# Sample state products from stacked key and value parts, two short passes each, three banks in turn

## The chip, the cores and the metric

The kernel is one program on one NeuronCore of a Trainium2 chip. Its engines run side by side and meet at semaphores: TensorE (PE; its weight loads are PEld), VectorE (DVE), ScalarE (ACT), GpSimd (POOL) and SyncE (SP, which here only issues transfers). ScalarE issues transfers too, on a queue of its own. The metric is the device time of one execution in microseconds; lower is better.

## The reference

The model is one layer of a hybrid decoder: convolution heads and retention heads from one input projection, one output projection, experts, an embedding gate. 512 prompt tokens and 8 sample batches of 8 tokens go through it. The change touches one line of it, the new retention state of the sample batches:

```python
    def step(r, blk):
        qc, kc, vc = blk
        s = jnp.einsum('nhid,nhjd->nhij', qc, kc) * dmat
        o = (jnp.einsum('nhij,nhje->nhie', s, vc)
             + jnp.einsum('nhid,nhde->nhie', qc, r) * xi[:, :, None])
        r = r * gc[:, None, None] + jnp.einsum('nhjd,nhje->nhde', kc * zeta[:, :, None], vc)
        return r, o
```

For a sample batch there is one such step, with 8 keys and values, and `r` starts from a state that is given. All is float32.

## The kernel before

The 576 tokens are five tiles: four of 128 prompt tokens (0 to 3) and one with the 64 sample tokens (4). Each engine has a program of its own, written by hand in the order in which it runs; a wait holds everything behind it on that engine. Weights come in slots of 1 MB, `ring`. Most matmuls split their float32 operands in a high part (a ScalarE copy into the type `fp32r`) and a low part (what is left, by VectorE or POOL) and add the products of parts, each in one short pass; a matmul on plain float32 takes several passes.

The stage in question lies between the input projection and the experts. PE runs the retention of tiles 0 to 3, the tiles of the output projection (`w_out_part(c, i)`, column block c, tile i) with blocks 12 and 13, `retention_out(4)`, `gated_T(4)`, then `sample_states((0, 1))`, the sample tile of blocks 12 and 13, `sample_states((2, 3))`, two transposes, and blocks 14 and 15 with the transposes of the second norm, `h2_T(i)`, and the router between them.

`sample_states` makes eight products n, two for each of four heads h (a = 0, 1 is the half with four batches). The eight batches share one product: the left side is the head's 64 decayed keys `kz`, the right side its 64 values laid out eight times and masked (`vmask`), so that the batch b's columns hold only the rows of its own tokens. The mask of an even head is made by POOL (`vm_done`), of an odd head by VectorE (`vm2_done`); each is a value row times `row8`, 1024 columns. The products go to banks 6 and 4 in turn; VectorE adds each to the decayed state in `states` (L1330, `rs_upd`). When all eight are in, ScalarE issues the norm vector `pbc` (0.5 MB) and the store of the states (2 MB, in rows of 512 bytes). The normed rows `h2[i]` lie where `states` lies (both in `front`), so VectorE's `norm2(0)` waits for that store (`rs_out`, L1352), and PE's `h2_T(0)` for `norm2(0)`.

SP's queue at this place: the rows of x for the residual, `ple_w` (1 MB, L489, after `o_done` 5, the end of `retention_out(4)`), then gate and up weights of expert 0 as slots 0 and 1 come free, then the others. `ple_w` lies on `qTs`, `qTx`, `kTs` and `Sm`; it is read by `ple_tile`, after the router's first tiles.

Of the kernel before, what the change touches and what calls it, by code (L numbers as in the profile page):

```python
# [29 lines left out]
P = 128  # L30
# [6 lines left out]
TT = 5  # L37
# [36 lines left out]
def constants():  # L74
# [22 lines left out]
    put("eye8", np.broadcast_to(np.eye(NB).reshape(1, -1), (P, NB * NB)))  # L97
    put("row8", (s[:, None] // NL == np.arange(NB)[None, :]))
    inv = (10000.0 ** (-np.arange(64, dtype=np.float64) / 64)).astype(np.float32)
# [26 lines left out]
def build(nc, ins, outs):  # L126
# [8 lines left out]
    with ExitStack() as ctx:  # L135
# [23 lines left out]
        down_hi = place("down_high", [P, CHUNK])  # L159
        uext = sb("uext", [P, CT, HIST + SEQ])  # L160
        sext = sb("sext", [P, CT, NB, HIST + NL])
        cv_r = place("cv_parts", [P, CHUNK])
        cv = sb("cv", [P, CT * T])
# [63 lines left out]
        qmask = flat_u[:, 0:NH * NB * NS].rearrange("p (h b t) -> p h b t", h=NH, b=NB)  # L227
        vmask = [t.rearrange("p (b e) -> p b e", b=NB) for t in (flat_s[0:NS, 0:NB * HD], cv[0:NS, 5 * PLE:5 * PLE + NB * HD])]
        pT = flat_u[:, 0:2 * T].rearrange("p (k t) -> p k t", k=2)
# [74 lines left out]
        def pair(b):  # L304
# [10 lines left out]
            xn_done zeroed dve_order pool_order pT_sb ple_sq ple_var ple_std ple_sb logit_sb gexp_done  # L315
            picks_done one_hot idx_done  xt_sb sil_done hid_done hT_ev y_ready zero_x cur_done
            pool_codes ticks first_in x2_low0 out_act ov_load ov_gather ov_cur zs_sum st_sb zg_sb sg_raw sg_sum
# [76 lines left out]
        def p_bank(i):  # L394

            return bank[7 if i < TT - 1 else 4]

        def columns(n):

            return ((0, 512), (512, D)) if n < TT - 1 else ((0, 512), (512, 768), (768, D))  # L400
# [39 lines left out]
        def gate_high(c):  # L440

            return (cat_r[:, CHUNK:2 * CHUNK], cv_r[:, :], ring_r[:, 4, :], ring_r[:, 5, :])[c]

# [5 lines left out]
        def _(sp):  # L449
# [34 lines left out]
            for i in range(TT):  # L484
                sp.wait_ge(S["og_done"], i + 1)
                sp.dma_start(z[0:rows(i), i, 0:2, :].rearrange("p a n -> p (a n)"), x_rows(i)).then_inc(x_in[i], 16)
            sp.wait_ge(S["o_done"], TT)
            sp.wait_ge(S["p_in"], 16 * TT)
# [66 lines left out]
        def _(pe):  # L555
# [204 lines left out]
            def sample_states(heads):  # L760
                for n in range(2 * heads[0], 2 * heads[-1] + 2):
                    h, a = n // 2, n % 2
                    pe.wait_ge(S["vm_done" if h % 2 == 0 else "vm2_done"], h // 2 + 1)
                    if n == 0:
                        pe.wait_ge(S["r_upd"], 1 + NH * (TT - 2))
                    if n >= 2:
                        pe.wait_ge(S["rs_upd"], n - 1)
                    mm(bank[(6, 4)[n % 2]][:, :], kz[0:NS, h * HD:(h + 1) * HD], vmask[h % 2][:, 4 * a:4 * a + 4, :],
                       True, True).then_inc(S["kvs_done"], 1)

# [321 lines left out]
        def _(dve):  # L1092
# [158 lines left out]
            def v_masks(h):  # L1251
                if h > 1:
                    dve.wait_ge(S["kvs_done"], 2 * h - 2)
                V.tensor_tensor(vmask[1], bc(z[0:NS, TT - 1, 2, h * HD:(h + 1) * HD], 1, NB),
                                bc(C("row8", NS), 2, HD), ALU.mult).then_inc(S["vm2_done"], 1)

            for i in range(TT):
# [22 lines left out]
                if i == 3:  # L1280
                    dve.wait_ge(S["cdone"], CT)
                    dve.wait_ge(S["zs_sum"], 6)
                    v_masks(1)
                    dve.wait_ge(S["hT_sb"], 2 * TT + 1)
                    V.tensor_tensor(cat_lo[:, 0:CT, 0:SEQ], catT[:, 0:CT, 0:SEQ], conv_hi[:, :, 0:SEQ].bitcast(F32),
                                    ALU.subtract).then_inc(S["hlo_sb"], 1)
                if i == TT - 1:
                    for t in range(1, TT - 1):
                        heads_low(t)
                    for t in range(TT - 1):  # L1290
                        add_x(12, t)
# [20 lines left out]
                for h in range(NH):  # L1312
                    V.tensor_scalar(z[0:r, i, 0, h * HD:(h + 1) * HD], bank[5][0:r, h * HD:(h + 1) * HD],  # L1313
                                    mv[0:r, h, 0:1], grs[0:r, h:h + 1], ALU.subtract, ALU.mult).then_inc(S["on_done"], 1)

            for i in range(TT - 1):
                add_x(13, i)
            dve.wait_ge(S["st_sb"], 2)
            V.tensor_tensor(stacks[0][:, :, 1, :], catT[:, 0:CT, SEQ:T], stacks[0][:, :, 0, :].bitcast(F32), ALU.subtract)
            for n in range(2 * NH):  # L1320
# [5 lines left out]
                if n == 1:  # L1326
# [3 lines left out]
                V.scalar_tensor_tensor(st, st, float(np.exp(NL * np.log(GAMMA[h]))),  # L1330
                                       bank[(6, 4)[n % 2]][:, :].rearrange("p (b e) -> p b e", b=4), ALU.mult,
                                       ALU.add).then_inc(S["rs_upd"], 1)
# [345 lines left out]
        def _(act):  # L1678
# [117 lines left out]
            for i in range(TT):  # L1796
# [23 lines left out]
                if i == TT - 2:  # L1820
                    w_high(12)
                if i == TT - 1:
                    heads_high(1)
                    w_high(13)
# [3 lines left out]
            heads_high(TT - 2)  # L1828
            A.activation(stacks[0][:, :, 0, :], catT[:, 0:CT, SEQ:T], ACT.Copy).then_inc(S["st_sb"], 1)
            act.wait_ge(S["zs_sum"], 8)  # L1830
            A.activation(z[0:NS, TT - 1, 3, :], z[0:NS, TT - 1, 3, :], ACT.Silu).then_inc(S["zg_sb"], 1)
# [249 lines left out]
        def _(pool):  # L2081
# [88 lines left out]
            def v_masks(h):  # L2170
                if h:
                    pool.wait_ge(S["kvs_done"], 2 * h - 2)
                else:
                    pool.wait_ge(S["zs_sum"], 6)
                G.tensor_tensor(vmask[0], bc(z[0:NS, TT - 1, 2, h * HD:(h + 1) * HD], 1, NB),
                                bc(C("row8", NS), 2, HD), ALU.mult).then_inc(S["vm_done"], 1)

# [5 lines left out]
            for i in range(TT):  # L2183
                r = rows(i)
                if i == TT - 1:
# [8 lines left out]
                    w_low(13)  # L2194
                if i == 1:
                    v_masks(0)
# [143 lines left out]
```

## Time and profile before

| | us |
|---|---|
| median of 3 runs (710.62 to 712.16) | 711.6 |
| the profiled execution | 710.11 |
| its span | 708.3 |
| PE busy in the span | 679.8 (96%) |
| VectorE / ScalarE / POOL busy | 564.3 / 401.3 / 273.2 |
| mean granted TensorE clock | 0.992 |

The profile is one execution. A timeline row gives start, duration, engine, line, operation, what it writes and reads, and how many instructions are merged; in brackets stands the idle time ahead of it and what ended that.
### The profile page before, as it was taken

The numbers are of one execution on the slowest core, as the hardware profiler recorded it, in microseconds if no ns is written. First come the engines' busy times: TensorE is split into PE (matmuls) and PEld (weight loads), VectorE is DVE, ScalarE is ACT, GpSimd is POOL, SyncE is SP. The second block draws the span as 40 slices with busy tenths as digits, with TensorE's granted clock in tenths as the row PEclk, the third lists the DMA queues.
The fourth block names the chain that finished last, engine by engine and source line by source line (L and its number), as shares of the span: only waits on it lengthen the run. The fifth ranks groups of instructions, "written<-read, shape, count | busy, mean of one in ns | idle before, by whom it ended". The sixth has DMA issues, their size and how long they took to land.

```text
span 708.3 us, 13342 instructions
## 1 busy us (share of the span) xinstructions
PE 679.8 (96%) x4892; PEld 623.1 (88%) x4892; DVE 564.3 (80%) x814; ACT 401.3 (57%) x539; POOL 273.2 (39%) x233
## 2 busy tenths in 40 slices
PE   7999999998999999979999999999999999998995
PEld 5999999998989889738999999999999999976884
DVE  4599999986782443658888998888898988968785
ACT  6431322334451222577888888888888988852222
POOL 1151497789346220023434444444444444210101
PEclk9999999999999999999999999999999999999998
DMA  9551421220057282716899899999999999675211
GB/s 293 187 149 38 142 93 60 83 97 12 1 171 235 82 260 91 284 38 219 321 343 351 333 353 352 353 358 364 392 369 381 369 370 365 234 289 190 75 60 59
DMA packets 51438, 156.14 MB, mean 220 GB/s; under 512 B 8842, under 2 KB 30538, under 8 KB 38331
## 3 DMA queue, kind: packets, MB, share of 16 engines
q1 hardware_dynamic: 35905, 133.97, 52.5%
q10 hardware_dynamic: 9346, 12.13, 5.2%
q0 software_dynamic: 6144, 9.45, 4.0%
q8 instruction: 28, 0.46, 0.2%
q14 instruction: 15, 0.12, 0.0%
HBM read 149.83 MB, written 17.59 MB: 236 GB/s over the span
## 4 chain that ended last, share of the span: by engine, by line
PE 74%; DVE 8%; POOL 5%; issue 5%; DMA 4%; ACT 2%; ACTq 0%; SPq 0%; POOLq 0%; DVEq 0%
PE bank L557 67%; PE bank L561 6%; DMA out<-front 1%; DMA ring<-in_w_in 1%; DVE front L1619 1%; POOL uext L2117 1%; DVE front L1620 1%; DMA uext<-expert_rows 1%; DVE z L1313 1%; DVE front L1646 1%; POOL z L2205 1%; POOL grs L2198 1%; POOL uext L2116 1%; ACT front L2027 1%; DVE z L1454 1%
## 5 line engine op out<-in xcount | busy, mean ns | idle before, releaser
L557 PE MATMUL bank<-ring_parts,hT_high 128*128 128x256 f32 (+1 forms) x1260 | 184.4, 289 | 0.1
L557 PEld LDWEIGHTS bank<-ring_parts,hT_high 128*128 128x128 f32 x1260 | 165.3, 189 | 4.1 <-DVE ring_parts L1219 0.3
L1342 DVE TENSOR_TENSOR ring_parts<-ring,catT_parts 128x2048 fp32r<-128x2048 f32 x64 | 146.0, 2281 | 1.0 <-ACT catT_parts L1874 1.0
L557 PE MATMUL bank<-catT_parts,hT_high 128*128 128x256 f32 (+1 forms) x1042 | 140.3, 285 | 1.7 <-issue 0.8
L557 PEld LDWEIGHTS bank<-catT_parts,hT_high 128*128 128x128 f32 x1042 | 128.9, 189 | 2.9 <-issue 1.0
L1874 ACT ACTIVATE catT_parts<-ring 128x2048 fp32r<-128x2048 f32 x64 | 123.6, 1931 | 5.4 <-PE bank L557 4.5
L1487 DVE TENSOR_TENSOR ring_parts<-ring,down_high 128x2048 fp32r<-128x2048 f32 x31 | 71.2, 2295 | 25.4 <-ACT down_high L1964 14.1
L1188 DVE SCALAR_TENSOR_TENSOR bank<-uext,cpar,bank 128x512 f32<-128x512 f32 x116 | 86.8, 749 | 0.0
L2261 POOL DMA_INDIRECT expert_rows<-front,cur_code x32 | 31.4, 983 | 130.7 <-issue 111.9
L2097 POOL TENSOR_TENSOR ring_parts<-ring,ring_parts 128x2048 fp32r<-128x2048 f32 x11 | 50.7, 4607 | 58.7 <-ACT ring_parts L1695 58.7
L557 PE MATMUL bank<-down_high,cv_parts 128*128 128x512 f32 x248 | 65.1, 404 | 0.0
L1946 ACT ACTIVATE front<-bank 128x512 f32<-128x512 f32 x64 | 34.9, 596 | 52.8 <-PE bank L557 52.8
L1964 ACT ACTIVATE down_high<-ring 128x2048 fp32r<-128x2048 f32 x31 | 59.8, 1928 | 0.0
L557 PEld LDWEIGHTS bank<-down_high,cv_parts 128*128 128x128 f32 x248 | 44.3, 189 | 8.3
L1695 ACT ACTIVATE ring_parts<-ring 128x2048 fp32r<-128x2048 f32 x15 | 28.6, 1910 | 30.7 <-PE bank L557 30.7
L1762 ACT ACTIVATE z<-bank 128x256 f32<-128x256 f32 x32 | 12.4, 386 | 58.6 <-PE bank L557 58.5
L1466 DVE TENSOR_TENSOR hT_high<-bank,hT_high 128x512 fp32r<-128x512 f32 x64 | 41.2, 685 | 3.5 <-ACT hT_high L1924 2.8
L557 PE MATMUL bank<-hT_high,ring_parts 128*128 128x320 f32 (+1 forms) x256 | 38.1, 300 | 3.1 <-POOL ring_parts L2129 2.4
L557 PEld LDWEIGHTS bank<-hT_high,ring_parts 128*128 128x128 f32 x256 | 35.8, 192 | 3.4 <-issue 2.6
L557 PE MATMUL bank<-ring_parts,hT_low 128*128 128x256 f32 x256 | 35.7, 282 | 0.0
L557 PE MATMUL bank<-ring_parts,catT_parts 128*128 128x256 f32 x224 | 33.2, 282 | 1.3 <-DVE catT_parts L1248 1.3
L1924 ACT ACTIVATE hT_high<-bank 128x512 fp32r<-128x512 f32 x63 | 34.3, 606 | 0.3 <-PE bank L561 0.3
(304 smaller groups left out, 1160.5 us busy)
## 6 DMA issues: line engine op xcount, KB each, us to landing
ring<-in_w_expert_gate SPq DMA_DIRECT2D x32, 1024.0 KB
ring<-in_w_expert_up SPq DMA_DIRECT2D x32, 1024.0 KB
ring<-in_w_expert_down SPq DMA_DIRECT2D x32, 1024.0 KB
ring<-in_w_in SPq DMA_DIRECT2D x12, 1024.0 KB
ring<-in_w_out SPq DMA_DIRECT2D x4, 1024.0 KB
ring<-in_w_ple_gate SPq DMA_DIRECT2D x4, 1024.0 KB
catT<-in_x_prompt SPq DMA_DIRECT2D x4, 512.0 KB, 5.2
z<-in_x_prompt SPq DMA_DIRECT2D x4, 512.0 KB, 6.8
```

The costliest lines, as they stand in the source:

```text
L557: return nc.tensor.matmul(out, lhsT, rhs, start=start, stop=stop, skip_group_check=True)
L561: return nc.tensor.transpose(out, in_, ident[0:k, 0:k])
L1188: V.scalar_tensor_tensor(out, uext[:, c, t:t + SEQ], tap, bank[7][:, :], ALU.mult, ALU.add).then_inc(S["convp"], 1)
L1342: V.tensor_tensor(ring_r[:, 3 * par + m, :], ring[:, 3 * par + m, :], cat_r[:, m * CHUNK:(m + 1) * CHUNK].bitcast(F32), ALU.subtract).then ...
L1466: m = V.tensor_tensor(XT_lo[:, par, 4 * a:4 * a + 4, :], bank[2 + a][:, :].rearrange("p (k s) -> p k s", k=4), XT_hi[:, par, 4 * a:4 * a + ...
L1487: V.tensor_tensor(ring_r[:, 3 * par + 2, :], ring[:, 3 * par + 2, :], down_hi[:, :].bitcast(F32), ALU.subtract).then_inc(S["dn_lo"], 1)
L1874: A.activation(cat_r[:, m * CHUNK:(m + 1) * CHUNK], ring[:, s, :], ACT.Copy).then_inc(S["w_hi"], 1)
L1924: A.activation(XT_hi[:, par, 4 * a:4 * a + 4, :], bank[2 + a][:, :].rearrange("p (k s) -> p k s", k=4), ACT.Copy).then_inc(S["xt_sb"], 1)
L1946: A.activation(yout[:, par, a * 512:(a + 1) * 512], bank[5 + a][:, :], ACT.Copy).then_inc(S["y_ready"], 1)
L1964: A.activation(down_hi[:, :], ring[:, 3 * par + 2, :], ACT.Copy).then_inc(S["dn_hi"], 1)
L2097: G.tensor_tensor(ring_r[:, c % 4, :], ring[:, c % 4, :], ring_r[:, 4 + c % 2, :].bitcast(F32), ALU.subtract).then_inc(S["w_lo"], 1)
L2261: G.indirect_dma_start(moe_d, bass.IndirectOffsetOnAxis(ap=cur_code[0:r, par:par + 1], axis=0), yout[0:r, par, :], None, bounds_check=2 * ...
```

## The change

The eight products now read stacked parts. Rows 0 to 63 and 64 to 127 of `k_high` both hold the high part of the keys (two ScalarE copies); `v_parts` holds the values' high part in its upper rows (ScalarE) and the low part in its lower rows (VectorE). One pass over 128 rows gives high times high plus high times low; a second pass over 64 rows adds `k_low` (VectorE) times the high values. The masks take 128 rows. The products go to banks 6, 4 and 5 in turn.

`k_high` lies on `qTs` and `k_low` on `qTx`. `ple_w` lands there, so its load now waits for the eighth product (`kvs_done` 8). VectorE's first mask moves from tile 3 to tile 4, POOL's first mask from tile 1 to behind `w_low(13)`.

```diff
-    put("row8", (s[:, None] // NL == np.arange(NB)[None, :]))
+    put("row8", (p[:, None] % NS // NL == np.arange(NB)[None, :]))
...
+        sext_r = place("sample_parts", [P, NB * HD])
...
-        vmask = [t.rearrange("p (b e) -> p b e", b=NB) for t in (flat_s[0:NS, 0:NB * HD], cv[0:NS, 5 * PLE:5 * PLE + NB * HD])]
+        vmask = [t.rearrange("p (b e) -> p b e", b=NB) for t in (sext_r[:, :], cv_r[:, 5 * PLE:5 * PLE + NB * HD])]
+        flat_low = x2_lo[:, :, :, :].rearrange("p a k t -> p (a k t)")
+        k_high, k_low, v_parts = flat_low[:, D:D + 512], flat_low[0:NS, D + 512:2 * D], front_r[:, 4 * D:4 * D + 512]
...
+        def state_bank(n):
+            return bank[(6, 4, 5)[n % 3]][:, :]
...
@@ SP @@
-            sp.wait_ge(S["o_done"], TT)
+            sp.wait_ge(S["kvs_done"], 2 * NH)
             sp.wait_ge(S["p_in"], 16 * TT)
             sp.dma_start(ple_w[:, :], w_ple[0].rearrange("(p k) n -> p (k n)", k=2)).then_inc(S["p_in"], 16)
...
@@ PE, sample_states @@
                     if n == 0:
                         pe.wait_ge(S["r_upd"], 1 + NH * (TT - 2))
-                    if n >= 2:
-                        pe.wait_ge(S["rs_upd"], n - 1)
-                    mm(bank[(6, 4)[n % 2]][:, :], kz[0:NS, h * HD:(h + 1) * HD], vmask[h % 2][:, 4 * a:4 * a + 4, :],
-                       True, True).then_inc(S["kvs_done"], 1)
+                        pe.wait_ge(S["on_done"], NH * TT)
+                        pe.wait_ge(S["k_parts"], 3)
+                    if n >= 3:
+                        pe.wait_ge(S["rs_upd"], n - 2)
+                    out, v = state_bank(n), vmask[h % 2][:, 4 * a:4 * a + 4, :]
+                    mm(out, k_high[:, h * HD:(h + 1) * HD], v, True, False)
+                    mm(out, k_low[:, h * HD:(h + 1) * HD], v[0:NS], False, True).then_inc(S["kvs_done"], 1)
...
@@ DVE @@
-                V.tensor_tensor(vmask[1], bc(z[0:NS, TT - 1, 2, h * HD:(h + 1) * HD], 1, NB),
-                                bc(C("row8", NS), 2, HD), ALU.mult).then_inc(S["vm2_done"], 1)
+                V.tensor_tensor(vmask[1], bc(v_parts[:, h * HD:(h + 1) * HD].bitcast(F32), 1, NB),
+                                bc(C("row8"), 2, HD), ALU.mult).then_inc(S["vm2_done"], 1)
...
                 if i == 3:
                     dve.wait_ge(S["cdone"], CT)
-                    dve.wait_ge(S["zs_sum"], 6)
-                    v_masks(1)
...
                     for t in range(1, TT - 1):
                         heads_low(t)
+                    dve.wait_ge(S["v_parts"], 1)
+                    V.tensor_tensor(v_parts[NS:P, :], z[0:NS, TT - 1, 2, :], v_parts[0:NS, :].bitcast(F32),
+                                    ALU.subtract).then_inc(S["v_parts"], 1)
+                    dve.wait_ge(S["v_parts"], 2)
+                    v_masks(1)
...
+            dve.wait_ge(S["k_parts"], 2)
+            dve.wait_ge(S["qm_done"], NH)
+            V.tensor_tensor(k_low, kz[0:NS, :], k_high[0:NS, :].bitcast(F32), ALU.subtract).then_inc(S["k_parts"], 1)
             for i in range(TT - 1):
                 add_x(13, i)
...
@@ ACT @@
                 if i == TT - 1:
+                    act.wait_ge(S["z_done"], 8 * TT)
+                    A.activation(v_parts[0:NS, :], z[0:NS, TT - 1, 2, :], ACT.Copy).then_inc(S["v_parts"], 1)
                     heads_high(1)
...
+            act.wait_ge(S["kz_done"], TT)
+            act.wait_ge(S["s_done"], TT)
+            act.wait_ge(S["qTx_sb"], TT)
+            for at in (0, NS):
+                A.activation(k_high[at:at + NS, :], kz[0:NS, :], ACT.Copy).then_inc(S["k_parts"], 1)
...
@@ POOL @@
                     w_low(13)
-                if i == 1:
                     v_masks(0)
```

On SP's queue the six loads around `ple_w` stood so before:

```order
L489 DMA ple_weights<-in_w_ple 128x2048 [waits p_in,o_done]
L453 DMA ring<-in_w_expert_gate 128x2048 [waits wo_done]
L453 DMA ring<-in_w_expert_up 128x2048 [waits wo_done]
L453 DMA ring<-in_w_expert_down 128x2048 [waits wo_done]
L453 DMA ring<-in_w_expert_up 128x2048
L453 DMA ring<-in_w_expert_gate 128x2048 [waits wo_done]
```

and stand so now:

```order
L496 DMA ple_weights<-in_w_ple 128x2048 [waits p_in,kvs_done]
L460 DMA ring<-in_w_expert_gate 128x2048 [waits wo_done]
L460 DMA ring<-in_w_expert_up 128x2048 [waits wo_done]
L460 DMA ring<-in_w_expert_down 128x2048 [waits wo_done]
L460 DMA ring<-in_w_expert_up 128x2048
L460 DMA ring<-in_w_expert_gate 128x2048 [waits wo_done]
```

The order is the same; the first load waits for another engine's later count, and all behind it wait with it.

On PE the first group of products (heads 0 and 1), between `gated_T(4)` and the sample tile of block 12, was this; `sext` and `cv` are the two masks:

```order
L561 MATMUL bank<-const,z 128x64 [waits oT_sb,og_done]
L561 MATMUL bank<-const,z 128x64 x3
L557 MATMUL bank<-sext,kz 128x512 [waits r_upd,vm_done]
L557 MATMUL bank<-sext,kz 128x512 [waits vm_done]
L557 MATMUL bank<-cv,kz 128x512 [waits rs_upd,vm2_done] x2
L557 MATMUL bank<-ring_parts,catT_parts 128x256 [waits hlo_sb,x1_sum]
```

and is this now (`sample_parts` and `cv_parts` are the masks, `x2T_low_parts` the keys' parts):

```order
L568 MATMUL bank<-const,z 128x64 [waits oT_sb,og_done]
L568 MATMUL bank<-const,z 128x64 x3
L564 MATMUL bank<-sample_parts,x2T_low_parts 128x512 [waits on_done,k_parts,r_upd,vm_done]
L564 MATMUL bank<-sample_parts,x2T_low_parts 128x512
L564 MATMUL bank<-sample_parts,x2T_low_parts 128x512 [waits vm_done]
L564 MATMUL bank<-sample_parts,x2T_low_parts 128x512
L564 MATMUL bank<-cv_parts,x2T_low_parts 128x512 [waits vm2_done]
L564 MATMUL bank<-cv_parts,x2T_low_parts 128x512
L564 MATMUL bank<-cv_parts,x2T_low_parts 128x512 [waits rs_upd,vm2_done]
L564 MATMUL bank<-cv_parts,x2T_low_parts 128x512
L564 MATMUL bank<-ring_parts,catT_parts 128x256 [waits hlo_sb,x1_sum]
```

Each product is two instructions instead of one, and the first eviction is waited for at the fourth product instead of the third.

## Rows read from the trace of the kernel before

**Rows 1.** The page, part 4: the chain's shares of the span, by engine.
```profile
PE 74%; DVE 8%; POOL 5%; issue 5%; DMA 4%; ACT 2%; ACTq 0%; SPq 0%; POOLq 0%; DVEq 0%
```

**Rows 2.** The chain in order of time: start us, us, what; 252 to 265.
```profile
252.31 0.70 DVE front L1330
...
253.42 9.95 DMA out<-front
...
263.49 1.29 DVE front L1353
```

**Rows 3.** Timeline of PE: start us, us, engine, line, operation, count, [idle, releaser].
```profile
200.76 1.06 PE L557 MATMUL bank<-z,kz 128*128 128x128 f32 x8
...
211.43 1.22 PE L557 MATMUL bank<-ring_parts,catT_parts 128*128 128x256 f32 x8 [1.17 <-DVE catT_parts L1248]
...
219.63 1.96 PE L557 MATMUL bank<-front,uext 128*64 128x128 f32 x16
...
240.46 1.93 PE L557 MATMUL bank<-sext,kz 64*128 64x512 f32 x4
...
250.33 1.95 PE L557 MATMUL bank<-cv,kz 64*128 64x512 f32 x4
...
264.83 1.16 PE L561 MATMUL bank<-const,front 128*128 128x128 f32 x8 [0.55 <-DVE front L1353]
```

**Rows 4.** Timeline of SP's queue, 180 to 300 us.
```profile
234.72 0.52 SPq L489 DMA_DIRECT2D ple_weights<-in_w_ple  x1
...
246.55 0.33 SPq L453 DMA_DIRECT2D ring<-in_w_expert_gate  x1
248.43 0.33 SPq L453 DMA_DIRECT2D ring<-in_w_expert_up  x1
```

**Rows 5.** Timeline of PE, 640 to 708 us: four short passes of 512 columns.
```profile
668.81 1.09 PE L557 MATMUL bank<-ring_parts,x2T_low_parts 128*128 128x512 f32 x4
```

**Rows 6.** Timeline of DVE, 195 to 280 us.
```profile
198.16 1.71 DVE L1254 TENSOR_TENSOR cv<-z,const 64x1024 f32<-64x1024 f32 x1
...
202.00 0.86 DVE L1297 SCALAR_TENSOR_TENSOR Rst<-Rst,bank 128x128 f32<-128x128 f32 x4
...
215.42 1.49 DVE L1248 TENSOR_TENSOR catT_parts<-catT,hT_high 128x512 fp32r<-128x512 f32 x1 [2.60 <-ACT hT_high L1794]
...
245.07 1.21 DVE L1254 TENSOR_TENSOR cv<-z,const 64x1024 f32<-64x1024 f32 x1
...
248.90 0.42 DVE L1239 TENSOR_TENSOR z<-bank,z 64x256 f32<-64x256 f32 x1
```

**Rows 7.** POOL: timeline, 180 to 280 us, and line 2190's durations (ns min/median/max).
```profile
214.24 4.66 POOL L2190 TENSOR_TENSOR uext<-qTx,const 128x512 f32<-128x512 f32 x4
...
248.61 4.54 POOL L2097 TENSOR_TENSOR ring_parts<-ring,ring_parts 128x2048 fp32r<-128x2048 f32 x1 [4.24 <-ACT ring_parts L1695]
...
L2190 POOL TENSOR_TENSOR uext<-qTx,const x4: 1083/1087/1532, 214.2 to 217.8; 128x512 f32<-128x512 f32 x4
```

**Rows 8.** Timeline of ACT, 195 to 280 us: a 64x512 activation.
```profile
215.59 0.62 ACT L1831 ACTIVATE z<-z 64x512 f32<-64x512 f32 x1
```

**Rows 9.** Windows 236:238 (last: share, GB/s); queues (packets, MB) in 258:260, 287:288, 291:292.
```profile
236.00:238.00 2.00, 2.00 (x19) 2.00 (x18) 0.42 (x1) 0.00 (x0) 0.00 (x0) 1.00 1.02 315
...
q10 hardware_dynamic: 1281, 0.66, 110.8%
...
q1 hardware_dynamic: 50, 0.41, 108.0%
...
q1 hardware_dynamic: 37, 0.30, 71.5%
q10 hardware_dynamic: 33, 0.14, 32.8%
```

**Rows 10.** Timeline of PE at 14 us; window 14:17 (PEclk third from last).
```profile
14.09 2.05 PE L557 MATMUL bank<-hT_high,ring_parts 128*128 128x256 f32 x8 [2.40 <-POOL ring_parts L2129]
...
14.00:17.00 3.00, 2.91 (x14) 2.94 (x14) 2.10 (x4) 2.29 (x6) 0.00 (x0) 0.50 1.08 301
```

More of the change, by code:

```diff
@@ L160, in build @@
         uext = sb("uext", [P, CT, HIST + SEQ])
+        sext_r = place("sample_parts", [P, NB * HD])
         sext = sb("sext", [P, CT, NB, HIST + NL])
-        cv_r = place("cv_parts", [P, CHUNK])
+        cv_r = place("cv_parts", [P, CT * T])
         cv = sb("cv", [P, CT * T])
@@ L315, in build @@
             xn_done zeroed dve_order pool_order pT_sb ple_sq ple_var ple_std ple_sb logit_sb gexp_done
-            picks_done one_hot idx_done  xt_sb sil_done hid_done hT_ev y_ready zero_x cur_done
+            picks_done one_hot idx_done  v_parts k_parts xt_sb sil_done hid_done hT_ev y_ready zero_x cur_done
             pool_codes ticks first_in x2_low0 out_act ov_load ov_gather ov_cur zs_sum st_sb zg_sb sg_raw sg_sum
@@ L440, in gate_high @@
         def gate_high(c):
-            return (cat_r[:, CHUNK:2 * CHUNK], cv_r[:, :], ring_r[:, 4, :], ring_r[:, 5, :])[c]
+            return (cat_r[:, CHUNK:2 * CHUNK], cv_r[:, 0:CHUNK], ring_r[:, 4, :], ring_r[:, 5, :])[c]
         LOADS = (4, 4, 4, 4, 0, 0)
@@ L1330, in _ @@
                 V.scalar_tensor_tensor(st, st, float(np.exp(NL * np.log(GAMMA[h]))),
-                                       bank[(6, 4)[n % 2]][:, :].rearrange("p (b e) -> p b e", b=4), ALU.mult,
+                                       state_bank(n).rearrange("p (b e) -> p b e", b=4), ALU.mult,
                                        ALU.add).then_inc(S["rs_upd"], 1)
@@ L2173, in v_masks @@
                 else:
-                    pool.wait_ge(S["zs_sum"], 6)
-                G.tensor_tensor(vmask[0], bc(z[0:NS, TT - 1, 2, h * HD:(h + 1) * HD], 1, NB),
-                                bc(C("row8", NS), 2, HD), ALU.mult).then_inc(S["vm_done"], 1)
+                    pool.wait_ge(S["v_parts"], 2)
+                G.tensor_tensor(vmask[0], bc(v_parts[:, h * HD:(h + 1) * HD].bitcast(F32), 1, NB),
+                                bc(C("row8"), 2, HD), ALU.mult).then_inc(S["vm_done"], 1)
             k_decay(0)
```

## The prediction

> **What bounds the kernel now.** The page's fourth part comes first: PE holds 74% of the chain that ended last [rows 1], so a change around one PE stage counts by how much earlier or later PE goes on from it. The chain in order of time, read from 250 to 265 us, shows that the stage of this change ends on a transfer: the last state eviction (252.31 plus 0.70), the store of the new sample states (issued 253.42, landed 9.95 later, at 263.37), `norm2(0)`, which writes over the stored rows (263.49 plus 1.29) [rows 2]. Then PE's timeline: four times two state products, the first pair at 240.46 and the last at 250.33, 1.93 and 1.95 us long, and at 264.83 the transposes of `h2_T(0)` after an idle of 0.55 [rows 3]. So PE came there at 264.28 and the store's landing let it go: two paths 0.55 apart. Last come the queues: SP issued `ple_w` at 234.72 and the two expert loads at 246.55 and 248.43, before the store [rows 4].
>
> **The change, part by part.**
>
> The products. One product before takes half of 1.93, 0.97 us [rows 3]; eight take 7.8. After, each is two short passes of 512 columns. Four such passes elsewhere take 1.09 with their tail [rows 5], so at most 0.27 each and about 0.25 in a row; sixteen take 4.0. A second pass over 64 rows instead of 128 I price alike. Gain on PE: 3.8.
>
> The evictions keep up. Banks 6, 4 and 5 stand empty for the first three products, the fourth waits for one eviction of 0.70. PE then goes 240.3 to 242.2 (four products), 3.95 us of `w_out` tiles to 246.2 (from the first pair to the last are 9.87, less three pairs of about 1.97 [rows 3]), second group to about 248.3 with 0.2 of waiting for an eviction. VectorE's mask of 1.21 lies beside the `w_out` tiles, its additions end about 0.95 after the last of them (two of 0.42 and a gap) [rows 6], at 247.15, and four evictions spaced 0.61 end at 249.65. Before it was 253.01: the store is issued 3.35 earlier, at 250.05, and PE is at `h2_T(0)` 3.9 earlier, at 260.4.
>
> Earlier parts. VectorE loses a mask of 1.71 at 198.16, but its next wait, at 202.00, is for PE's products that end at 201.82 [rows 3, 6]; of the 1.71 only about 0.15 is won, at most the 1.17 that PE waits at 211.43 [rows 3]. The low half of the values and the mask now stand at about 216, beside POOL's query masks, which end at 218.90; PE needs them at 219.63 [rows 3, 7]. Both engines slow each other there: one of the four masks took 1.53 against a median of 1.09 [rows 7], and VectorE's 512 columns 1.49 [rows 6]. Two VectorE instructions more (0.7 and 1.2 alone) can push POOL by up to 0.9, less the 0.73 of slack: 0 to 0.2 late. I take it against the 0.15: zero. POOL's first mask comes after `w_low(13)`, some 14 us ahead of the products; ScalarE's three copies, 0.62 each by its row of the same shape [rows 8], and VectorE's `k_low`, at most 0.70 like an eviction [rows 2], lie beside PE's own tiles. `w_low(14)` starts when ScalarE's copy is done, near 246.3, and takes 4.54 [rows 7]: 250.9, about when PE's third pass of that tile wants it; 0.1 at most.
>
> The load that waits longer. `ple_w` waited for `o_done` and now waits for the eighth product, since the keys' parts lie where it lands. SP issues in order, so the loads of expert 0 stand behind it: three loads of 1.05 MB start at 248.4 instead of 234.72, 246.55 and 248.43. ScalarE's queue issues the norm vector (0.52 MB) and the store (2.10 MB) 1.6 later. What the same 16 engines then must move before the store is down:
> - the three loads, 3.15 MB: at 0.41 MB/us, as such loads go in a queue (one microsecond at 287), 7.7 us; at 0.315, as `ple_w` alone went at 236, 10.0 [rows 9];
> - vector and store: 9.95 from issue to landing before, of which 2.62 MB at the store's 0.33 MB/us [rows 9] are 8.0, and 1.95 the way there and back.
>
> The store's packets are 512 bytes (0.66 MB in 1281), the loads' 8 KB (0.41 MB in 50) [rows 9]. Where both queues had work, at 291, 37 packets of the one went with 33 of the other [rows 9]: packet for packet, so 512 bytes for each 8 KB until the loads are through. Even with equal bytes the store is last, for it starts later and has the most left; only if it were served first would it not be. Landing: 248.4 + 1.95 + 7.7 + 8.0 = 266.05. With the 1.46 from landing to `h2_T(0)` [rows 2, 3] that is 267.5, 2.7 later than 264.83.
>
> PE's clock. PE would then stand from 260.4 to 267.5. After an idle of 2.40 at 14.09 the granted clock was 0.50 over 14 to 17 us, the lower level of 1.2 GHz [rows 10]. Three microseconds at half speed lose 1.5; the stretch after `h2_T(0)` is dense PE work, so I take 1.5, bounds 0 and 1.7.
>
> Sum: +2.7 and +1.5 make +4.2. The profiled execution took 710.1 (span 708.3 and 1.8 around it): 714.3. The median shown, 711.6, lies 1.5 above that execution; on its level the forecast is 715.8. Nothing later takes it back: the router waits for these tiles and the experts for the router.
>
> **Rivals.**
>
> A, the engines overlap loads and store. At 291 both queues together moved 0.44 MB in 1 us (0.30 and 0.14) [rows 9]; at that rate 5.77 MB take 13.1, the store lands at 263.45 and PE goes on 0.1 later than before, 711.7, or 713.2 if the clock falls in the 4.5 us of idle. Against it: those were 4 KB packets, and 512-byte packets alone reached 0.33 with the engines 110% busy [rows 9]. The Trainium skill's page "DMA: Bandwidth & Descriptors" (section "Specifications") sides with this rival: 512 bytes are enough for line rate, 435 GB/s. By it, an estimate, 13.3 us and a landing at 263.6. The store's 328 GB/s disagrees.
>
> B, the other side: ScalarE's queue is served ahead of SP's. Then the store needs its 9.95 from 250.05 and lands at 260.0; `h2_T(0)` starts at 261.45, 3.4 earlier, PE idles only 1.1 and the clock stays: 708.2. It decides as soon as the store lands before 263.4. For it: two issues only 1.6 us apart; against it the even packets at 291 [rows 9].
>
> C, the passes are not short: if each pass takes as long as half a product before, 0.49, PE saves nothing, the loads start at 252.2, 3.8 later, and so does everything: +6.6 and the clock's 1.5, 719.7. Against it the 1.09 for four [rows 5].
>
> **How the numbers follow.** Forecast 0.71, A 0.13, B 0.10, C 0.06. The forecast's own range is 712.8 (some overlap, or no fall of the clock) to 718.3 (loads at 0.315). Over all cases 712.6 to 719.2 leaves out B, A's lower half and part of C. 0.2% are 1.4 us, about what a measurement of this kernel tells from no change. Slower by more: forecast, C and half of A, 0.82; within it 0.08, A's other half and the edges; faster 0.10, B.
>
> **What would show it.** The eight products in about 4.0 us instead of 7.8, kvs done near 248.4, last eviction near 249.7: right up to there. SP's three issues within 1.5 us of each other at about 248.4, and the store landing 16 us after its issue instead of 9.95. PE idle about 7 us before `h2_T(0)`, granted clock 0.50 behind it. The prediction is wrong if the store lands before about 264.5, or if PE idles that long and the rest of the span shrinks.

## The result and the profile after

The changed kernel takes 718.71 us (median of 4 runs, 716.33 to 720.51), the kernel before 711.88 beside it: a ratio of 1.0103, 95% interval 1.0081 to 1.0125, so 7.3 us slower (5.8 to 8.9). Forecast were +4.2 and 715.8, with a range of its own up to 718.3 and one over all cases up to 719.2; the median lies above the first, and by the ratio the time is 719.2, the end of the second. The sign and the chain of causes are as forecast; one term, the length of a pass, was not.

The profiled execution took 716.33 (span 714.5). The chain of waits in order of time (start us, us, what), which answers to [rows 2]:

```profile
250.48 0.70 DVE front L1346
...
251.61 16.78 DMA out<-front
...
268.52 1.29 DVE front L1369
```

The store is issued 1.81 earlier than before, at 251.61, but lands 16.78 later instead of 9.95: at 268.39 instead of 263.37. `h2_T(0)` starts 5.03 later, after 7.41 of idle instead of 0.55.

PE's timeline of the products and of `h2_T(0)` (start us, us, operation, count, in brackets the idle time ahead; four passes are two products, and a merged row names the shape of its first pass only), which answers to [rows 3]:

```profile
239.72 1.77 PE L564 MATMUL bank<-sample_parts,x2T_low_parts 128*128 128x512 f32 x4
241.42 1.80 PE L564 MATMUL bank<-cv_parts,x2T_low_parts 128*128 128x512 f32 x4
...
247.05 1.68 PE L564 MATMUL bank<-sample_parts,x2T_low_parts 128*128 128x512 f32 x4
248.66 1.78 PE L564 MATMUL bank<-cv_parts,x2T_low_parts 128*128 128x512 f32 x4
...
269.86 1.97 PE L568 MATMUL bank<-const,front 128*128 128x128 f32 x8 [7.41 <-DVE front L1369]
```

Four passes take 1.68 to 1.80, where the four passes of [rows 5] take 1.09. In all 7.03 instead of 7.89 (1.93 + 2.03 + 1.98 + 1.95 before): PE saves 0.86, not 3.8. Why, can be read in the timeline of the weight loads (PEld; in brackets the load's idle time before it):

```profile
239.71 0.19 PEld L564 LDWEIGHTS bank<-sample_parts,x2T_low_parts 128*128 128x128 f32 x1
240.14 0.18 PEld L564 LDWEIGHTS bank<-sample_parts,x2T_low_parts 64*128 64x128 f32 x1 [0.24 <-issue]
240.57 0.19 PEld L564 LDWEIGHTS bank<-sample_parts,x2T_low_parts 128*128 128x128 f32 x1 [0.25 <-issue]
241.00 0.18 PEld L564 LDWEIGHTS bank<-sample_parts,x2T_low_parts 64*128 64x128 f32 x1 [0.24 <-issue]
```

A load of 0.18 to 0.19, then 0.24 in which nothing is loaded, then the next: one pass in 0.43. Load and pass stand one behind the other, and loads over 128 and 64 rows take turns. In the kernel before, the loads of the four passes of [rows 5] all have 128 rows and stand close together:

```profile
668.58 0.88 PEld L557 LDWEIGHTS bank<-ring_parts,x2T_low_parts 128*128 128x128 f32 x4
```

SP's queue, which answers to [rows 4]:

```profile
250.47 0.33 SPq L496 DMA_DIRECT2D ple_weights<-in_w_ple  x1
250.84 0.43 SPq L460 DMA_DIRECT2D ring<-in_w_expert_gate  x1
251.32 0.43 SPq L460 DMA_DIRECT2D ring<-in_w_expert_up  x1
```

All three loads start behind the eighth product, within 0.85 us of each other and ahead of the store. The queues (packets, MB, share of the engines) in 256 to 258, in 260 to 261 and in 262 to 264 (q1 is SP's, q10 ScalarE's), which answer to [rows 9]:

```profile
q1 hardware_dynamic: 57, 0.47, 62.5%
q10 hardware_dynamic: 57, 0.23, 29.7%
...
q1 hardware_dynamic: 45, 0.37, 88.8%
q10 hardware_dynamic: 46, 0.02, 7.8%
...
q10 hardware_dynamic: 1352, 0.69, 114.1%
q1 hardware_dynamic: 4, 0.00, 0.1%
```

While loads are there, one packet of the one queue goes for one of the other: first 57 of 8 KB with 57 of the norm vector's 4 KB, then 45 of 8 KB with 46 of the store's 512 bytes, so that the store gets 0.02 MB beside 0.37. When the loads are through, the store's packets go alone, at 0.35 MB/us. Last the clock, by windows (start:end, length, busy time and count of PE, PEld, DVE, ACT and POOL, then the granted clock, the engines' DMA share, GB/s):

```profile
264.00:266.00 2.00, 0.00 (x0) 0.00 (x0) 0.00 (x0) 0.00 (x0) 0.00 (x0) 0.97 1.15 348
266.00:268.00 2.00, 0.00 (x0) 0.00 (x0) 0.00 (x0) 0.00 (x0) 0.00 (x0) 0.50 1.00 303
...
270.00:272.00 2.00, 2.00 (x10) 2.00 (x11) 0.60 (x3) 1.46 (x4) 0.00 (x0) 0.50 0.66 258
272.00:274.00 2.00, 2.00 (x17) 2.00 (x16) 1.91 (x3) 0.47 (x1) 0.00 (x0) 0.82 0.05 12
```

At 0.50 (1.2 GHz) the transposes of `h2_T(0)` take 1.97 instead of the 1.16 of [rows 3].

### The profile page after: what moved, and what is told of

The parts are those of the page before. It is cut to its first block, busy times and chain, and to the rows that moved or that the text cites. A ratio compares the mean times of both kernels' runs of the same rounds, so it can differ in the third digit from the quotient of the medians.

```text
span 714.5 us, 13349 instructions
## 1 busy us (share of the span) xinstructions
PE 679.2 (95%) x4892; PEld 623.5 (87%) x4892; DVE 569.0 (80%) x816; ACT 403.1 (56%) x542; POOL 275.6 (39%) x233
## 4 chain that ended last, share of the span: by engine, by line
PE 74%; DVE 9%; issue 5%; POOL 4%; DMA 4%; ACT 2%; ACTq 0%; POOLq 0%; SPq 0%; DVEq 0%
PE bank L564 68%; PE bank L568 6%; DMA out<-front 2%; DVE front L1635 1%; POOL uext L2140 1%; DVE front L1636 1%; DMA uext<-expert_rows 1%; DVE z L1326 1%; DVE front L1662 1%; POOL z L2227 1%; POOL grs L2220 1%; POOL uext L2139 1%; DVE scratch L1129 1%; ACT front L2050 1%; DVE z L1470 1%
```

## The experiments

The times of single profiles differ by some us ahead of this stage: the first product starts at 238.99 to 241.58 over the 14 profiles, with both kinds of products spread over that. Most of the spread goes with the clock near the program's start. In e9, which starts the stage at 241.47, and in e14, at 239.62, it reads so over 20 to 30 us (columns as above):

```profile
20.00:30.00 10.00, 9.28 (x59) 9.13 (x60) 5.21 (x7) 2.46 (x3) 1.35 (x1) 0.83 0.75 267
...
20.00:30.00 10.00, 9.64 (x74) 9.44 (x75) 5.15 (x7) 3.13 (x5) 0.99 (x1) 1.00 0.77 271
```

The six profiles with 0.83 there (e2, e3, e4, e8, e9, e11) start the stage at 240.90 to 241.58, six with 1.00 all the way at 238.99 to 239.82; the kernel before (240.46) has the 0.83 over 10 to 20, e7 (240.59) over 160 to 170. So the table counts inside the stage. "Store" is from the first product to the issue of the store, "landing" from there to its end, "h2_T" from the first product to `h2_T(0)`, "behind" from `h2_T(0)` to the first product of the per-layer tiles on PE, the stretch in which a fallen clock shows. All are differences of rows of the timelines and chains. In e11 the store's end is not on the chain; in the last four the store is cut.

| run | ratio to before (95%) | store | landing | h2_T | behind |
|---|---|---|---|---|---|
| before | | 12.96 | 9.95 | 24.37 | 24.49 |
| changed | 1.0103 (1.0081 to 1.0125) | 11.89 | 16.78 | 30.14 | 25.77 |
| e1 | 1.0134 (1.0104 to 1.0165) | 12.99 | 16.89 | 31.35 | 26.41 |
| e2 | 1.0005 (0.9987 to 1.0024) | 11.84 | 9.99 | 23.30 | 24.51 |
| e4 | 0.9986 (0.9964 to 1.0009) | 11.87 | 10.09 | 23.43 | 24.50 |
| e3 | 1.0080 (1.0052 to 1.0108) | 11.32 | 16.52 | 29.32 | 25.76 |
| e10 | 1.0112 (1.0086 to 1.0137) | 12.19 | 16.57 | 30.24 | 27.12 |
| e7 | 1.0117 (1.0091 to 1.0142) | 11.89 | 18.08 | 31.45 | 26.07 |
| e11 | 1.0086 (1.0063 to 1.0109) | 11.90 | | 31.32 | 24.39 |
| e8 | 0.9992 (0.9977 to 1.0008) | 11.32 | 10.39 | 23.18 | 24.52 |
| e9 | 0.9957 (0.9943 to 0.9971) | cut | | 22.05 | 24.41 |
| e12 | 0.9998 (0.9982 to 1.0014) | cut | | 23.68 | 24.41 |
| e13 | 0.9974 (0.9959 to 0.9989) | cut | | 22.54 | 24.42 |
| e14 | 0.9954 (0.9938 to 0.9971) | cut | | 20.52 | 24.42 |

### The loads: e1, e2, e4

e1, the kernel before with the later load alone:

```diff
-            sp.wait_ge(S["o_done"], TT)
+            sp.wait_ge(S["kvs_done"], 2 * NH)
```

> The kernel before, with its products as they were; only SP's load of `ple_w` waits for the eighth product instead of `o_done`. Theory (the loads ahead of the store are the loss, and the short passes win back what little they save on PE): three loads start at 252.2, the eighth product's end, and in the changed kernel the store landed 18 us after that point: landing near 270.2 instead of 263.37, `h2_T(0)` near 271.7 instead of 264.83, PE idle about 7 us there, granted clock 0.5 behind it for some 2 to 3 us. Time +7 to +9 us against the kernel before, about 719 to 721, a little slower than the changed kernel. Rival (the loss comes from the added copies, masks and passes, and the transfers are covered): within 1.5 us of the kernel before.

Median 720.3. Its chain of waits:

```profile
252.81 16.89 DMA out<-front
...
269.83 1.29 DVE front L1353
...
271.17 1.97 PE bank L561 x8
```

This one line makes the kernel before 9.4 us slower, a little more than forecast, and none of the new copies, masks or passes is in it. Against it the whole change is some 2 us better by the ratios, whose intervals overlap. In the stage the passes save about 1: the store is issued 1.10 earlier and `h2_T(0)` starts 1.21 earlier; 0.64 more lies behind it, where the clock shows.

e2, the changed kernel with the keys' parts in another buffer, so that the load need not wait (ScalarE's copies move behind `o_done`):

```diff
-        k_high, k_low, v_parts = flat_low[:, D:D + 512], flat_low[0:NS, D + 512:2 * D], front_r[:, 4 * D:4 * D + 512]
+        k_high, k_low, v_parts = down_hi[:, 0:512], down_hi[0:NS, 512:1024], front_r[:, 4 * D:4 * D + 512]
...
-            sp.wait_ge(S["kvs_done"], 2 * NH)
+            sp.wait_ge(S["o_done"], TT)
...
```

> The changed kernel with the keys' parts kept in the high rows of the convolution's buffer instead of where `ple_w` lands, so that SP's load waits for `o_done` again as before; ScalarE copies the keys' high parts after `o_done`, ahead of its work for the last tile. All passes as in the changed kernel. Theory: loads at about 234, 245 and 249 as before, the store issued near 251.6 lands 9.95 later, at 261.5, `h2_T(0)` near 263, PE idle under 1 us, clock full: -1 to -3 us against the kernel before, -8 to -10 against the changed one. Rival (added work is the loss): still 4 us or more above the kernel before.

e4, the changed kernel with its loads behind the store instead of ahead of it:

```diff
-            sp.wait_ge(S["kvs_done"], 2 * NH)
+            sp.wait_ge(S["rs_out"], 16)
```

> The changed kernel, but SP's loads wait until the store of the sample states has landed, so that the store has the engines to itself. Theory: store issued near 251.6, landing near 261.5, `h2_T(0)` near 263 with under 1 us of idle, 1.8 earlier than before; `ple_w` then lands near 267 and the gate and up halves near 273, which PE wants only at its next stages: -1 to -2.5 us against the kernel before. What could take it back is a wait of the per-layer tiles or the first expert for the late loads: then between -1 and +4. Rival (added work is the loss): no better than the changed kernel, +5 to +7.

The store's row in the chain of e2, then of e4:

```profile
252.74 9.99 DMA out<-front
...
252.82 10.09 DMA out<-front
```

In both the store lands in 10 us again, the granted clock stays at 1.00, and the loss is gone: 711.04 and 710.02 beside 710.94. That refutes the rival of all three, added work as the loss. The gain that I expected, 1 to 3 us, is there inside the stage (1.07 and 0.94 in the column h2_T) at its lower end, but is not settled in the whole time, whose intervals reach from -2.6 to +1.7 us. And the loads could wait for the store at no cost that shows.

### The passes: e3, e10

e3, the low part of the keys on 128 rows (a second VectorE subtraction makes the other half), the loads as in the changed kernel:

```diff
...
-                    mm(out, k_low[:, h * HD:(h + 1) * HD], v[0:NS], False, True).then_inc(S["kvs_done"], 1)
+                    mm(out, k_low[:, h * HD:(h + 1) * HD], v, False, True).then_inc(S["kvs_done"], 1)
...
```

> The changed kernel, but the keys' low part stands on both row halves, so that the second pass of each product runs over all 128 rows as the first does (low keys times low values are added, a term that the changed kernel leaves out). One VectorE subtraction of 64 rows more. Theory 1 (a pass takes 0.43 because passes over 128 and 64 rows take turns, and the next weights then load only after the pass): passes at a pitch of 0.22 to 0.27, eight products in 4 us instead of 7, kvs_done 8 near 247.6, everything behind it 2.5 to 3 earlier: -2.5 to -3.5 us against the changed kernel, still slower than the kernel before by 3 to 5. Theory 2 (the weight load of these float32 parts never lies beside a pass of 512 columns, whatever its rows): pitch stays 0.43, time within 1 us of the changed kernel.

The weight loads, and PE behind the first group of products:

```profile
241.47 0.76 PEld L564 LDWEIGHTS bank<-sample_parts,x2T_low_parts 128*128 128x128 f32 x4
242.27 0.41 PEld L564 LDWEIGHTS bank<-cv_parts,x2T_low_parts 128*128 128x128 f32 x2
```

```profile
241.47 1.19 PE L564 MATMUL bank<-sample_parts,x2T_low_parts 128*128 128x512 f32 x4
242.50 1.28 PE L564 MATMUL bank<-cv_parts,x2T_low_parts 128*128 128x512 f32 x4
...
245.06 0.71 PE L564 MATMUL bank<-ring_parts,catT_parts 128*128 128x256 f32 x4 [1.29 <-DVE front_parts L1255]
```

Twice as many rows, and four passes every 1.03 us instead of 1.70: theory 1. The weight loads now run on beside the passes. The Trainium skill's page "TensorE: Matmul & The Clock Gate" (section "Step-by-step: what each phase is for") says that the next weights load while a matmul runs, if the row groups don't conflict or the load goes to the background buffer, and that the row count doesn't matter to the time of a load. On the time of a load the traces agree (0.19 for 128 rows, 0.18 for 64). On the overlap they agree for loads of equal rows (0.25 a pass) and not for loads of 128 and 64 rows in turn (0.43), and the measurement decides; which of the two conditions is missing there, no run shows.

The time followed only in part: 715.62, about 1.6 below the changed kernel by the ratios, where 2.5 to 3.5 were expected, and the intervals overlap; `h2_T(0)` comes 0.82 earlier in the stage. PE, earlier by 1.2 after the first group, stood 1.29 for a VectorE instruction that the changed kernel has on time; what that is shows in e14.

e10, two high passes and then two low ones:

```diff
-                    out, v = state_bank(n), vmask[h % 2][:, 4 * a:4 * a + 4, :]
-                    mm(out, k_high[:, h * HD:(h + 1) * HD], v, True, False)
-                    mm(out, k_low[:, h * HD:(h + 1) * HD], v[0:NS], False, True).then_inc(S["kvs_done"], 1)
+                    v = [vmask[h % 2][:, 4 * b:4 * b + 4, :] for b in range(2)]
+                    mm(state_bank(n), k_high[:, h * HD:(h + 1) * HD], v[a], True, False)
+                    if a == 1:
+                        for b in range(2):
+                            mm(state_bank(n - 1 + b), k_low[:, h * HD:(h + 1) * HD], v[b][0:NS], False, True).then_inc(S["kvs_done"], 1)
```

> The changed kernel with the passes of two products grouped: two high passes over 128 rows, then two low ones over 64, so that PE changes its number of rows half as often. Loads and store as in the changed kernel. Theory (each change of rows costs about 0.19, the next weight load's time, because that load does not lie beside the pass): of the pitches half are 0.25 and half 0.43, a group of four products takes 2.7 instead of 3.4; -1 to -1.6 us against the changed kernel. Rival (any pass with 64 rows, or the load ahead of it, is slow by itself): the two high passes follow each other at 0.25 and the low ones not, or nothing changes; within 0.7 us of the changed kernel.

```profile
239.53 0.30 PEld L564 LDWEIGHTS bank<-sample_parts,x2T_low_parts 128*128 128x128 f32 x2
240.19 0.29 PEld L564 LDWEIGHTS bank<-sample_parts,x2T_low_parts 64*128 64x128 f32 x2 [0.36 <-issue]
240.85 0.19 PEld L564 LDWEIGHTS bank<-cv_parts,x2T_low_parts 128*128 128x128 f32 x1 [0.37 <-issue]
```

Two loads of equal rows stand together, also the two of 64 rows, and each pair of passes takes 0.66, a quick one and a slow one. So not the 64 rows are slow: each change of the row count, either way, costs about 0.2. My time was wrong here: no gain (719.42). Two products are now done together and one pass later, and VectorE adds them one by one, so PE stood 0.21 for an addition in each group and 0.63 for the VectorE instruction that cost e3 its 1.29; the column "store" rose to 12.19. Behind `h2_T(0)`, 1.35 more than in the changed kernel was lost: the granted clock was still 0.59 in 274 to 276, where the changed kernel had 1.00.

### The clock: e7, e11

The changed kernel, with passes on PE whose results nobody reads, ahead of `h2_T(0)` (80 in e11):

```diff
+                if i == 1:
+                    pe.wait_ge(S["pT_sb"], 2)
+                    idle_products(60, 7)
                 if i >= 1:
                     h2_T(i - 1)
```

> The changed kernel with 60 idle products of 256 columns, whose results nobody reads, put on PE just ahead of `h2_T(0)`, where it stands idle for 7.41 us; at the 0.12 us that such a pass takes on PE they fill about 7. Everything else as in the changed kernel, the wait for the store included. Theory (the wait and the clock are two separate losses): the granted clock stays 1.00 from 264 to 274, `h2_T(0)` starts where it did, its eight transposes take 1.16 instead of 1.97: -1.3 to -2.5 us against the changed kernel, still 3 to 5 above the kernel before. Rival (the clock's fall costs nothing beyond the wait, or falls anyway): within 0.7 us of the changed kernel.

No gain: 719.67. The store landed 18.08 after its issue here, the idle products ended 2.15 us before PE was let go, and the granted clock, 1.00 up to 272, was 0.59 and 0.55 in the two windows behind.

```profile
272.04 1.78 PE L568 MATMUL bank<-const,front 128*128 128x128 f32 x8 [2.15 <-DVE front L1372]
```

```profile
272.00:274.00 2.00, 1.97 (x10) 1.97 (x11) 0.79 (x3) 1.29 (x3) 0.00 (x0) 0.59 0.61 244
```

> The changed kernel with 80 idle products instead of 60 ahead of `h2_T(0)`. With 60 they took 6.72 us, ended 2.15 before the store let PE go, and the granted clock fell to 0.55 behind it all the same; 80 take 8.96 and end about when the store lands. Theory (the clock is a loss of its own, and dense work up to the landing keeps it): granted clock 1.00 right behind `h2_T(0)`, from its start to the first per-layer product 24.5 us as in the kernel before, instead of 25.8 to 27.1: -1.3 to -2.5 us against the run with 60, 717 to 718.5. Rival (idle products keep nothing): 26 us there, and no difference.

The rows of e11:

```profile
263.92 8.91 PE L564 MATMUL bank<-counters 128*128 128x256 bf16 x80
272.66 1.05 PE L568 MATMUL bank<-const,front 128*128 128x128 f32 x8
```

```profile
272.00:274.00 2.00, 2.00 (x20) 1.94 (x18) 1.10 (x4) 1.11 (x2) 0.00 (x0) 1.00 0.49 195
```

With PE busy up to the landing the clock stays at 1.00 (2.4 GHz), the transposes take 1.05, and the stretch behind takes 24.39, as before. 718.26, 1.4 below e7, though the intervals of the two ratios overlap, so this is shown in the stage and not in the whole time; the idle products ran 0.4 past VectorE's end (270.91 + 1.29). In both runs the store landed later after its issue (18.08, and 17.5 by e11's view of the transfers) than in the others with late loads (16.52 to 16.89); why, no run shows. So the clock is a loss of its own: over the five kernels that idle without such a cover to the end, the stretch behind is 25.76 to 27.12 instead of 24.49, 1.3 to 2.6 us.

### Where the shorter passes could pay: e8, e9, e12, e13, e14

e8 is e2 and e3 together.

> Two edits of the runs so far together: the keys' parts in the convolution's buffer (loads as early as in the kernel before) and the low part on all 128 rows (passes of 0.25). Theory: PE saves 3.5 us in the two groups of products, but the store cannot be issued until VectorE's evictions are through, which in the run with 128 rows was 11.3 us after the first product, against 13.0 in the kernel before; the store then takes 9.95 as before. From the first product to `h2_T(0)` 22.7 us instead of 24.4, PE idle there near 2.5, long enough to put the clock at risk: -0.5 to -2 us against the kernel before. Rival (what the stage wins is lost in earlier stages, where VectorE and POOL carry the new parts): no difference to the kernel before.

711.18, 0.6 below (-1.6 to +0.6), the stage 1.2 shorter (1.7 expected): near the expectation's weak end, and in the whole time not to be told from its rival, no difference. The store still takes 10.39 and PE waits 0.99 for it.

e9 cuts the store of e8 by heads:

```diff
+            for h in (0, 1):
+                sp.wait_ge(S["rs_upd"], 2 * h + 2)
+                sp.dma_start(ret_s[0].rearrange("b h d e -> d b h e")[:, :, h, :], states[:, :, h, :]).then_inc(S["rs_out"], 16)
             sp.wait_ge(*used(12))
+            sp.wait_ge(S["rs_out"], 64)
             load(0, ring[:, 0, :], gate_rows(0))
...
+            for h in (2, 3):
+                act.dma_start(ret_s[0].rearrange("b h d e -> d b h e")[:, :, h, :], states[:, :, h, :]).then_inc(S["rs_out"], 16)
             act.dma_start(pbc, ple_norm_g[0].partition_broadcast(P)).then_inc(S["pbc_in"], 16)
-            act.dma_start(ret_s[0].rearrange("b h d e -> d b h e"), states).then_inc(S["rs_out"], 16)
...
```

> The run before it (128 rows, parts elsewhere), with the store of the sample states cut into four, one head each: two go out on SP's queue as soon as their evictions are done, in the middle of the stage, two on ScalarE's queue at its end, ahead of the norm vector; the loads of expert 0 wait until all four have landed. Theory (the store's 9.95 us is the bound of the stage, and 8 of it are bytes): at the stage's end 1.05 MB is left, 3.2 us and 1.95 of way, so it lands near 5.2 after its issue, ahead of PE; `h2_T(0)` without a wait, from the first product 20.3 to 21.3 us instead of 24.4; -3 to -4 us against the kernel before, if the late expert loads cost nothing, as in the run where they waited for the store. Rival (PE has other waits there, or four stores of 512-byte packets are no faster): above -1.

708.32, 3.1 below the kernel before (2.1 to 4.1), and `h2_T(0)` without a wait: `263.52 1.06`. The stage won 2.3 and not the 3.1 to 4.1 expected: PE again waited 1.28 for the same VectorE instruction as in e3.

e12 is the kernel before with that cut store (and the loads behind it) alone, e13 is e9 with the low part on 64 rows.

> The kernel before, with its products as they were, and only the store cut into four and the loads of expert 0 behind it, as in the run that beat it by 3.1 us. Theory (the store was the bound by 0.55 only, so without shorter products PE can win no more than its 0.55 of idle time there): 0 to -0.8 us against the kernel before; the 3.1 need both edits. Rival (the cut store is the whole gain): -2.5 to -3.5.

> The kernel that beat the kernel before by 3.1 us, but with the low part of the keys on 64 rows as in the changed kernel, so that its passes go at 0.43 again. Theory: a group of four products takes 3.4 instead of 2.1 us; of the 2.6 on PE about 1 was given back there, since VectorE's evictions held the last two passes and ScalarE's and POOL's halves of the next weight tile came late (PE's chain went through POOL up to 253.9). So `h2_T(0)` 1 to 2 us later after the first product than the 22.05 there, still without a wait: -1 to -2.5 us against the kernel before. Rival (the pass length no longer matters once the store is out of the way): the same -3.

Both times are as the theory had them: 711.35 (-0.1 us, -1.3 to +1.0) and 710.01 (-1.9, -2.9 to -0.8). The cut store alone wins 0.69 in the stage, little more than its 0.55 of idle time; the passes pay only once the store is out of the way. Whether they take 0.43 or 0.25 then is a difference of 0.49 in the stage (22.54 and 22.05), not of the 1 to 2 expected, and the intervals of the two times overlap: e9 gives 1.28 back to the VectorE instruction, which e13 has on time. With that wait gone (e14) the difference is 2.02.

e14 settles the 1.28. In e9 POOL's mask for head 2 (it may start when the second product is done, which is now early) and VectorE's low half of the last heads began 0.1 us apart:

```profile
242.75 1.90 POOL L2204 TENSOR_TENSOR sample_parts<-front_parts,const 128x1024 fp32r<-128x1024 f32 x1 [7.41 <-PE bank L568]
```

```profile
242.85 2.08 DVE L1259 TENSOR_TENSOR front_parts<-catT,front_parts 128x256 fp32r<-128x256 f32 x1
```

In the changed kernel VectorE was 0.3 ahead and took 0.42. The Trainium skill's page "SBUF — State Buffer" (section "Who interferes with whom") calls the pair of ports that these two share an exclusive lock, where the order of issue decides who blocks. VectorE's end here, 244.93, 0.28 behind POOL's 244.65, agrees. e14 lets POOL wait:

```diff
                 if h:
                     pool.wait_ge(S["kvs_done"], 2 * h - 2)
+                    pool.wait_ge(S["hlo_sb"], 2 * TT + 1)
```

> The kernel with 128 rows and the store in four, with one wait more: POOL's third mask of values waits for VectorE's low half of the last heads (256 columns). In the run without it the two began within 0.1 us of each other, that instruction took 2.08 instead of 0.42, and PE waited 1.29 for it; this, and not the length of the passes, is where the rest of the short passes' gain went. Theory: VectorE's instruction back at 0.42, PE's wait gone, the second group of products 1.3 earlier, `h2_T(0)` 20.8 us after the first product instead of 22.05; -4 to -4.5 us against the kernel before, where the run without the wait had -3.1. Rival (PE then waits for ScalarE's and POOL's halves of the next weight tile, which are no earlier): 21.5 to 22, and -3 to -3.5.

```profile
241.00 0.42 DVE L1259 TENSOR_TENSOR front_parts<-catT,front_parts 128x256 fp32r<-128x256 f32 x1
```

```profile
260.14 1.06 PE L572 MATMUL bank<-const,front 128*128 128x128 f32 x8
```

VectorE back at 0.42, PE's wait gone, the stage 3.85 shorter than before (20.52; 20.8 expected). The whole time, 707.36, is 3.3 below the kernel before (2.1 to 4.4), less than the 4 to 4.5 expected; e9 and e14 were not timed beside each other, so its lead over e9 is shown in the stage only. It is the best version in the stage, and some 11 us better than the changed kernel, by ratios that each stand against the kernel before.

## Why the prediction was right and wrong

By its own steps:

- **The products: the step that failed.** "A second pass over 64 rows instead of 128 I price alike", 0.25 each. The four passes of [rows 5] all have 128 rows; passes of 128 and 64 rows in turn take 0.43 (e3 and e10 show that it is the change of rows). The gain on PE was 0.86 and not 3.8, and the eighth product ended 10.72 after the first (239.72 to 250.44) instead of 8.1. The loads start with it, so this alone puts the landing 2.6 later than forecast, of the 3.1 by which the stage missed. Equal rows alone would not have brought the 8.1: in e3 the eighth product ended 9.97 after the first, since PE waited 1.29 for VectorE beside POOL's mask, a wait that the sum does not have; with that gone it is 8.46 (e14).
- **Rival C** had 0.49 a pass and 719.7, with a chance of 0.06. Its time was the right one, its reason half right: the passes themselves are short (0.25), the weight loads between them are not hidden. I dismissed it by [rows 5] alone, without asking whether those four had the same shape.
- **The evictions** kept up. With passes as fast as forecast (e3), PE waited 0.26 for one in the second group, where 0.2 was forecast.
- **Earlier parts: zero.** Held as far as the rows can tell: `retention_out(4)` started at 218.83 without a wait, though VectorE's and POOL's work slowed each other as expected (the low half of the values, 512 columns, took 1.46 where 0.7 alone was forecast, the four query masks 5.12 instead of 4.66). A shift of 0.2 cannot be seen against the spread of the profiles.
- **The load that waits.** Right in mechanism and size: from the first load's issue to the store's landing 17.65 forecast, 17.92 measured (250.47 to 268.39), with packets one to one. e1 shows that it alone makes the loss, e2 and e4 that nothing else does. Rivals A and B fall with it: where both queues had work they moved 0.35 to 0.41 MB/us together, not 0.44, and the store was last.
- **PE's clock.** 1.5 forecast, with an upper bound of 1.7; 1.28 in this profile, but 1.92 in e1 and 2.63 in e10, so the bound was too low. e11 gets it back.
- **The sum.** In the profiled execution: +5.77 in the stage (forecast +2.7), +1.28 for the clock, -0.74 because the stage began earlier in this execution, in all +6.3 at `h2_T(2)` and +6.2 at the end. The other three runs are 2 to 4 us longer. No profile shows what differs in them; two of them have a lower mean granted clock (0.982 and 0.981 against the profiled 0.989, the third 0.988), and a larger clock loss as in e10 would give 1.3. The profiled execution is the fastest of the four, so that its 716.33 lies near the 715.8 is luck.

## What to carry to other kernels

A pass is priced by the row of a stream of the same shapes: in this stage four passes of equal row count took 1.03 us and four of alternating count 1.70, so filling the low part up to 128 rows, with more arithmetic, was quicker. A buffer that is borrowed from a later load moves that load, everything behind it on its queue, and whatever must leave the chip at that time; here 3 MB of loads put 1 us ahead of a store cost more than the whole edit could win. When a stage ends on a store, cut the store before the arithmetic is shortened: each alone gave nothing that could be measured, together they gave 3 us.

## What the runs showed of the hardware

- Weight loads of equal row count run beside the pass before them (0.23 to 0.26 a pass of 512 columns in e3); a load whose row count differs from that of the pass before waits for its end, in either direction, some 0.2 us each time.
- VectorE's 256 columns took 2.08 instead of 0.42 when a POOL instruction of 1.90 had begun 0.1 earlier (e9; e14 changes only that order). The additions out of the PSUM banks were not slowed: all eight took 0.67 to 0.69 in the changed kernel, those beside the same kind of POOL instruction (241.57 to 243.47) too.
- PE's granted clock fell to 0.55 to 0.59 after an idle of only 2.15 that followed 6.72 of passes of 256 columns (e7), and not at all where such passes ran up to the next work (e11). In e8 and e2, idle for 0.99 and 0.60 behind the dense output projection, it stayed at 1.00.
